# Raw rows turned on arrival, the norm's factor applied at eviction, and the first loads reordered

## The chip, the cores and the metric

The kernel runs as one program on one core of a Trainium2 chip. The core has a matrix engine (TensorE, PE in the profile), a vector engine (VectorE, DVE), a scalar engine (ScalarE, ACT), a general engine (GpSimd, POOL) and a queue engine (SyncE, SP) that only issues transfers. Each engine runs its own list of instructions in order and waits on semaphores that the others raise. The metric is the device time of one execution in microseconds (us). Three runs of the kernel before took 1082.08, 1082.17 and 1083.73 us: a median of 1082.17.

## The reference, cut to what matters

One layer of a decoder over 512 prompt rows and 64 sample rows (8 requests of 8 tokens) of width 1024: a combined input projection that feeds retention and dilated window attention, cross-attention into a memory, and a mixture of 32 experts. The change lies in the first step alone, the normed input projection:

```
def rmsnorm(x, g):
    y = x * rsqrt(mean(x * x, axis=-1, keepdims=True) + EPS)
    return y * g

h = rmsnorm(x, g_mix)          # x: 576 rows of 1024
z = h @ w_in                   # w_in: 1024 x 3584
q_r, k_r, v_r, g_r, q_a, k_a, v_a = split(z, 7)   # seven blocks of 512 columns
```

The factor `rsqrt(...)` is one number for each row, and so commutes with the product: `(r * x * g) @ w = r * ((x * g) @ w)`. The gain `g` is one number for each column of `x`, and has to be put on ahead of the product.

## The kernel before

**Stages.** The program is a row of stages, each a block in which all engines have their part: `load_constants`, `project_in`, `mix`, `project_middle`, `cross_attend`, `project_back`, `route`, `experts`. A block ends when all engines have come to its end. The change touches the first two and the helper `dense` that `project_in` is made of; the other calls of `dense` have no norm, and keep their order.

**`load_constants`.** SP issues the transfers of the rows `x` (five tiles: four of 128 rows, one of 64; 512 KB each, 256 KB the last) and of the first two blocks of weights (2 MB each) in the order x0, x1, w0, x2, x3, x4, w1. ACT issues 17 constants, the first two of which are the identity matrix `ident` and the gain `g_mix`; these two have a semaphore of their own (`first_in`).

**`dense` with a norm.** For each row tile n: ACT squares the rows and sums them (L224), POOL makes the factor `rstd` from the sum (L208 and L211), ACT writes the rows times the factor into `in_normed` (L227), PE turns them with eight transposes into PSUM banks 4 and 5 (`turn`, L342), and DVE puts the gain on while it stores them in `ht` (`scale_rows`, L288, two halves). Then `ht` is split into a high part `in_hth`, which ACT makes (L241), and a rest `in_htl`, which DVE makes (L298). Each block of weights is split the same way, in four parts of 128x1024: `in_wh` on ACT (L235) and `in_wl` on DVE (L304).

**`product(k)`** with k = 5 b + n is block b of the weights for row tile n: 24 matmuls of 128x512 (L362 to L364: high by high, high by rest, rest by high, for eight chunks c); the sample tile needs 16 (L359, L360). At n = 0 it waits for part c/2 of the split weights at every second chunk. ACT then evicts the bank into `z` (`store`, L456), and in block 0 takes an exponential of it too (L462). Block b may be loaded over block b-2 once all five products of block b-2 are done.

**Order.** PE's list in block 0 is turn 0, turn 1, product 0, turn 2, product 1, turn 3, product 2, turn 4, product 3, product 4. The retention's work of later blocks hangs on products by number (`hooks`). DVE waits for the other 15 constants (`constants_in`) in its first hook, behind block 0's splits.

Of the kernel before, what the change touches and what calls it, by code (L numbers as in the profile page):

```python
# [137 lines left out]
class Weights:  # L138
# [3 lines left out]
    def __init__(self, nc, m, name, blocks, at, hi_at):  # L142
        self.blocks, self.sent = blocks, 0
        self.w = [m.at(f"{name}_w{i}", at[i], [C8, 512]) for i in range(2)]
        self.lo = [m.at(f"{name}_wl{i}", at[i], [C8, 512], F32R) for i in range(2)]
        self.hi = [m.at(f"{name}_wh{i}", hi_at[i], [C8, 512], F32R) for i in range(2)]
        self.loaded = [nc.alloc_semaphore(name=f"{name}_w_loaded{i}") for i in range(2)]

# [7 lines left out]
def dense(nc, m, name, src, weights, tiles, store, hooks={}, gain=None, widths=None, junk_at=None, arrived=None, later=None, few_from=None):  # L156
# [21 lines left out]
    sq_done, var_done, rstd_done, xs_done = s("sq_done"), s("var_done"), s("rstd_done"), s("xs_done")  # L178
# [9 lines left out]
    if normed:  # L188
        junk = [m.at(f"{name}_normed{i}", junk_at + 1024 * i, [D]) for i in range(2)]
    full = lambda n: slice(n * P, (n + 1) * P)  # L190

    with nc.Block() as block:
        @block.sync
        def _(sp):
            for b in range(weights.sent, nb):
                if b >= 2:
                    sp.wait_ge(mm_done, (b - 1) * nt)
                weights.load(sp)
            if later is not None:
                later(sp, mm_done)  # L200

        @block.gpsimd
        def _(pool):
            if normed:
                for n in range(nt):
                    r = widths[n]
                    pool.wait_ge(sq_done, n + 1)
                    pool.tensor_scalar(m.stat[:r, 8 + n:9 + n], m.stat[:r, n:n + 1], 1.0 / D, EPS,  # L208
                                       ALU.mult, ALU.add).then_inc(var_done, 1)
                    pool.wait_ge(var_done, n + 1)  # L210
                    pool.tensor_tensor(m.stat[:r, 16 + n:17 + n], m.stat[:r, 8 + n:9 + n],  # L211
                                       m.neghalf[:r, 0:1], ALU.pow).then_inc(rstd_done, 1)
            if "gpsimd" in hooks:
                hooks["gpsimd"](pool)

        @block.scalar
        def _(act):
# [12 lines left out]
            def split_w(b):  # L230
                act.wait_ge(loaded[b % 2], 16 * (b // 2 + 1))
                if b >= 2:
                    act.wait_ge(mm_done, (b - 1) * nt)
                for i in range(PARTS):
                    act.activation(wh[b % 2][:, part(i)], w[b % 2][:, part(i)], ACT.Copy).then_inc(wh_done, 1)  # L235
# [18 lines left out]
            if normed:  # L254
                norm(0)
                norm(1)
            split_rows(0)
            split_w(0)
            split_rows(1)
            if normed:  # L260
                for n in range(2, min(4, nt)):
                    norm(n)
            for n in range(2, nt):
                split_rows(n)
                if n == nt - 1:
                    split_w(1)
                finish(n - 2)
                if normed and n + 2 < nt:
                    norm(n + 2)
            if nt == 2:  # L270
                split_w(1)
# [8 lines left out]
        def _(dve):  # L280
            if normed and arrived is not None:
                arrived(dve, 0)
# [18 lines left out]
            def split_w(b):  # L301
                for i in range(PARTS):
# [3 lines left out]

            if normed:
                scale_rows(0)
                scale_rows(1)
            split_rows(0)  # L310
            split_w(0)
            for n in range(1, nt):
                if normed and n >= 2:
                    scale_rows(n)
                split_rows(n)
            for b in range(nb):
                if b + 1 < nb:
                    split_w(b + 1)
# [11 lines left out]
        def _(pe):  # L330
            if normed and arrived is not None:
                arrived(pe, 0)
# [12 lines left out]
            def product(k):  # L345
# [7 lines left out]
                for c in range(C8):  # L353
                    if n == 0 and c * PARTS % C8 == 0:
# [14 lines left out]
            if normed:  # L369
                for n in range(nt):  # L370
                    turn(n)
                    if n:
                        product(n - 1)
                product(nt - 1)
            for k in range(nt if normed else 0, nb * nt):
# [3 lines left out]


def load_constants(nc, m, a):

    with nc.Block() as block:
        zeroed = m.sem("neghalf_set")

        @block.sync
        def _(sp):
            xp = a["x_prompt"].rearrange("a (t p) d -> p (a t) d", p=P)
            for t in range(NT - 1):
                sp.dma_start(m.x[:, t, :], xp[:, t, :]).then_inc(m.rows_in[t], 16)  # L390
                if t == 1:
                    m.w_in.load(sp)
            sp.dma_start(m.x[:NS, NT - 1, :], a["x_sample"].rearrange("b i d -> (b i) d")).then_inc(m.rows_in[NT - 1], 16)
            m.w_in.load(sp)

        @block.scalar
        def _(act):
            for n, (dst, src) in enumerate(m.constant_loads):
                act.dma_start(dst, src).then_inc(m.first_in if n < 2 else m.constants_in, 16)

        @block.vector
        def _(dve):
            dve.memset(m.neghalf[:], -0.5).then_inc(zeroed, 1)


def project_in(nc, m, a):
# [41 lines left out]
    def store(act, bank, b, t):  # L448
# [7 lines left out]
        return act.activation(z[ZB[b]][:rows(t), t, :], bank[:rows(t), :], ACT.Copy)  # L456
# [286 lines left out]
    def arrived(eng, n):  # L743
        if eng is nc.scalar:
            eng.wait_ge(m.rows_in[n], 16)
        else:
            eng.wait_ge(m.first_in, 32)

    def later(sp, mm_done):
# [15 lines left out]
        for e in range(2):  # L765
# [5 lines left out]
          {"scalar": scalar, "vector": vector, "gpsimd": gpsimd, "tensor": tensor, "stored": in_stored.append},  # L771
# [1904 lines left out]
def trunk_step(nc, a):  # L2676

    with ExitStack() as ctx:
# [35 lines left out]
        m.rows_in = [nc.alloc_semaphore(name=f"token_rows{t}_in") for t in range(NT)]  # L2714
        m.first_in = nc.alloc_semaphore(name="first_constants_in")
# [12 lines left out]
        stages = (load_constants, project_in, mix, project_middle,  # L2728
# [95 lines left out]
```

## Time and profile before

| | |
|---|---|
| median of three runs | 1082.17 us |
| span of the profiled execution, first to last instruction | 1078.8 us |
| what lies around the span, against the median | 3.4 us |
| PE, DVE, ACT busy in the span | 878.4, 523.3, 352.8 us |
| first matmul of a product | 25.18 us |
| end of block 0's products, about | 55.4 us |
| end of the last load of expert weights | 1035.6 us |

The profile gives one execution: times in it count from the first instruction. The execution's own time is its span and what lies around it; no other time of that one execution is given, so the 3.4 us are the difference to the median of the runs. A row of the timeline has the start, the duration, the engine, the line, what is written and read, and in square brackets how long the engine had stood idle and what released it. `x8` behind a row means eight instructions merged into one row. `PEq`, `SPq` and so on are the queues that feed an engine. Back-to-back matmuls overlap, so that their pace is the distance between two starts, not a duration.

### The profile page before, as it was taken

The numbers are of one execution on the slowest core, as the hardware profiler recorded it, in microseconds if no ns is written. First come the engines' busy times: TensorE is split into PE (matmuls) and PEld (weight loads), VectorE is DVE, ScalarE is ACT, GpSimd is POOL, SyncE is SP. The second block draws the span as 40 slices with busy tenths as digits, with TensorE's granted clock in tenths as the row PEclk, the third lists the DMA queues.
The fourth block names the chain that finished last, engine by engine and source line by source line (L and its number), as shares of the span: only waits on it lengthen the run. The fifth ranks groups of instructions, "written<-read, shape, count | busy, mean of one in ns | idle before, by whom it ended". The sixth has DMA issues, their size and how long they took to land. (4 is left out here: it accounts for less than half of the span.)

```text
span 1078.8 us, 14366 instructions
## 1 busy us (share of the span) xinstructions
PE 878.4 (81%) x5695; PEld 622.6 (58%) x5695; DVE 523.3 (49%) x867; ACT 352.8 (33%) x641; POOL 130.4 (12%) x152
## 2 busy tenths in 40 slices
PE   2989999997888776799899678889629997778790
PEld 1877888886665554688788557668524443223230
DVE  2557537674556654554736465552453333132335
ACT  4633313323445644555733234353200110010010
POOL 0100005370000000002403100000001111110100
PEclk9999999999899988899999799989758999898895
DMA  8022221539799766803342235754466999999957
GB/s 273 1 78 79 78 75 44 176 123 271 233 274 285 243 177 210 327 1 117 118 156 78 78 121 211 288 193 187 156 276 243 418 419 421 421 420 420 420 215 271
DMA packets 80135, 231.86 MB, mean 215 GB/s; under 512 B 23105, under 2 KB 23745, under 8 KB 65601
## 3 DMA queue, kind: packets, MB, share of 16 engines
q1 hardware_dynamic: 68784, 219.61, 56.1%
q0 software_dynamic: 4608, 9.45, 2.3%
q10 hardware_dynamic: 6672, 1.85, 0.8%
q8 instruction: 47, 0.77, 0.3%
q14 instruction: 24, 0.19, 0.1%
HBM read 219.47 MB, written 18.74 MB: 221 GB/s over the span
## 5 line engine op out<-in xcount | busy, mean ns | idle before, releaser
L2406 PE MATMUL bank<-gate_up,slot_rows_t 128*64 128x512 f32 x512 | 128.3, 658 | 26.1 <-DMA gate_up<-w_exp_up 24.2
L2406 PEld LDWEIGHTS bank<-gate_up,slot_rows_t 128*64 128x64 f32 x512 | 42.2, 151 | 110.0 <-issue 77.9
L2611 DVE TENSOR_TENSOR slot_rows_t<-bank,g_moe 128x512 f32<-128x512 f32 x32 | 20.7, 686 | 150.2 <-PE bank L2400 150.2
L362 PE MATMUL bank<-in_wh,in_hth 128*128 128x512 f32 x224 | 90.2, 403 | 3.1 <-DVE in_wl L304 3.1
L363 PE MATMUL bank<-in_wl,in_hth 128*128 128x512 f32 x224 | 88.4, 395 | 0.0
L364 PE MATMUL bank<-in_wh,in_htl 128*128 128x512 f32 x224 | 88.2, 394 | 0.0
L1378 PE MATMUL bank<-mid_wh,mid_hth 128*128 128x512 f32 x160 | 63.5, 397 | 5.5 <-DVE mid_wl L1544 5.5
L2420 PE MATMUL bank<-down,hidden_t 128*64 128x512 f32 x256 | 58.5, 597 | 8.4 <-issue 7.3
L2564 ACT ACTIVATE swish<-bank 128x256 f32<-128x256 f32 x16 | 6.1, 384 | 176.3 <-PE bank L2406 176.3
L1379 PE MATMUL bank<-mid_wl,mid_hth 128*128 128x512 f32 x160 | 62.8, 393 | 0.0
L943 PE MATMUL bank<-ident,k_half 128*128 128x128 f32 x320 | 45.0, 294 | 14.1 <-ACT window_k_t L1071 9.2
L943 PEld LDWEIGHTS bank<-ident,k_half 128*128 128x128 f32 x320 | 38.0, 150 | 23.7 <-ACT window_k_t L1071 10.9
L1381 PE MATMUL bank<-mid_wh,mid_htl 128*128 128x512 f32 x128 | 50.4, 394 | 0.0
L362 PEld LDWEIGHTS bank<-in_wh,in_hth 128*128 128x128 f32 x224 | 42.8, 191 | 12.7 <-issue 3.5
L364 PEld LDWEIGHTS bank<-in_wh,in_htl 128*128 128x128 f32 x224 | 42.7, 191 | 9.2
L363 PEld LDWEIGHTS bank<-in_wl,in_hth 128*128 128x128 f32 x224 | 42.8, 191 | 8.5
L304 DVE TENSOR_TENSOR in_wl<-in_w,in_wh 128x1024 fp32r<-128x1024 f32 x28 | 32.4, 1220 | 20.8 <-ACT in_wh L235 20.8
L2420 PEld LDWEIGHTS bank<-down,hidden_t 128*64 128x64 f32 x256 | 20.2, 136 | 35.6 <-issue 35.6
L1544 DVE TENSOR_TENSOR mid_wl<-mid_w,mid_wh 128x1024 fp32r<-128x1024 f32 x32 | 39.0, 1279 | 2.9 <-ACT mid_wh L1403 2.9
L456 ACT ACTIVATE z<-bank 128x512 f32<-128x512 f32 (+1 forms) x35 | 20.4, 588 | 56.9 <-PE bank L364 47.4
L1378 PEld LDWEIGHTS bank<-mid_wh,mid_hth 128*128 128x128 f32 x160 | 30.4, 190 | 11.8 <-issue 5.7
L2353 POOL DMA_INDIRECT slot_rows<-moe_rows_dram,slot_token x16 | 16.5, 1028 | 152.3 <-PE bank L2400 117.7
(363 smaller groups left out, 1837.0 us busy)
## 6 DMA issues: line engine op xcount, KB each, us to landing
gate_up<-w_exp_gate SPq DMA_DIRECT2D x32, 1024.0 KB, 22.4
gate_up<-w_exp_up SPq DMA_DIRECT2D x32, 1024.0 KB, 24.7
down<-w_exp_down SPq DMA_DIRECT2D x32, 1024.0 KB, 23.5
in_w<-w_in SPq DMA_DIRECT2D x7, 2048.0 KB, 8.0
k_half<-cache_win_k SPq DMA_DIRECT2D x48, 256.0 KB, 5.0
v_half<-cache_win_v SPq DMA_DIRECT2D x48, 256.0 KB, 4.5
k_half<-cache_win_k SPq DMA_DIRECT2D x8, 1024.0 KB, 10.3
v_half<-cache_win_v SPq DMA_DIRECT2D x8, 1024.0 KB, 8.7
```

The source lines that it names most:

```text
L304: dve.tensor_tensor(wl[b % 2][:, part(i)], w[b % 2][:, part(i)], wh[b % 2][:, part(i)].bitcast(F32), ALU.subtract).then_inc(wl_done, 1)
L362: pe.matmul(o, hi, wh[b % 2][:, c, :], start=(c == 0), stop=False)
L363: pe.matmul(o, hi, wl[b % 2][:, c, :], start=False, stop=False)
L364: last = pe.matmul(o, lo, wh[b % 2][:, c, :], start=False, stop=(c == C8 - 1))
L943: last = pe.transpose(m.bank[KEY_BANK[c]][:, q * P:(q + 1) * P], win.k[part][:, c % HC, q * P:(q + 1) * P], m.ident[:, :])
L1378: pe.matmul(o, hi, wh[:, c, :], start=(c == 0), stop=False)
L1379: last = pe.matmul(o, hi, wl[:, c, :], start=False, stop=(sampled(k) and c == C8 - 1))
L1381: last = pe.matmul(o, lo, wh[:, c, :], start=False, stop=(c == C8 - 1))
L1544: dve.tensor_tensor(M.lo[b][:, part(i)], M.w[b][:, part(i)], M.hi[b][:, part(i)].bitcast(F32), ALU.subtract).then_inc(wl_done, 1)
L2406: last = pe.matmul(bank[64 * h:64 * h + 64, :], B.xt[k % 2][:, c, 64 * h:64 * h + 64], B.gu[k % 3][h][:, :, c, :], start=(c == 0), stop=(c ...
L2420: last = pe.matmul(m.bank[4 + j][64 * h:64 * h + 64, :], B.hidt[n % 2][:, k, 64 * h:64 * h + 64], B.dn[n % 3][h][:, k, 512 * j:512 * j + 5 ...
L2611: dve.tensor_tensor(B.xt[k % 2][:, 4 * j:4 * j + 4, :], four(m.bank[j][:]), over(m.g_moe[:, 4 * j:4 * j + 4], P), ALU.mult).then_inc(xt_ev, 1)
```

## The change

Rows are turned as they come from memory: `turn` reads `x` and waits for the row tile's own semaphore (and at n = 0 for `first_in`), not for the norm. ACT's scaled copy (L227) is gone; its square stays. The factor is put on at the eviction, as a per-row `scale` operand of `store`, in all seven blocks (35 evictions); in block 0 the eviction waits for `rstd`. Turn n+1 stands inside product n of block 0, ahead of chunk 2. The stage `load_constants` is gone as a block. SP now issues x0, two halves of w0 (1 MB each, with a semaphore each), x1, x2, x3, x4, w1, and then the other 15 constants; ACT issues only `ident` and `g_mix`. ACT splits w0 ahead of the square of tile 1, and w1's first parts are split between the row tiles.

ACT, start of the program; before:

```order
L399 DMA causal<-c_causal 128x128
L399 DMA causal_s<-c_causal_s 128x64
L383 UNCONDITIONAL_BRANCH
L216 UNCONDITIONAL_BRANCH
L224 ACT_TABLE_LOAD
L224 ACTIVATE in_normed_220,stat<-x 128x1024
L227 ACTIVATE in_normed_220<-x,stat 128x1024
L224 ACTIVATE in_normed_221,stat<-x 128x1024
L227 ACTIVATE in_normed_221<-x,stat 128x1024
L241 ACTIVATE in_hth<-ht 128x8x128
L235 ACTIVATE in_wh_100<-in_w_96 128x1024 x4
```

ACT, start of the program to the split of tile 2's rows; now:

```order
L736 DMA g_mix<-g_mix 128x8
L232 ACT_TABLE_LOAD
L232 ACTIVATE in_squared_174,stat<-x 128x1024
L249 ACTIVATE in_hth<-ht 128x8x128
L243 ACTIVATE in_wh_100<-in_w_96 128x1024 x4
L232 ACTIVATE in_squared_175,stat<-x 128x1024
L249 ACTIVATE in_hth<-ht 128x8x128
L232 ACTIVATE in_squared_174,stat<-x 128x1024
L441 ACTIVATE z_53<-bank,stat 128x512
L447 ACTIVATE z_51<-z_53 128x512
L249 ACTIVATE in_hth<-ht 128x8x128
L243 ACTIVATE in_wh_101<-in_w_97 128x1024
```

The fifteen constants and a block's end are gone from ACT's list, both scaled copies too, and the split of w0 (`in_w_96` into `in_wh_100`) stands two activations behind the start; the eviction (L441) now reads `stat`, and one part of w1 (`in_w_97`) is split right behind tile 2's rows.

PE, from the start into product 0; before:

```order
L342 MATMUL bank<-ident,in_normed_220 128x128 x8
L342 MATMUL bank<-ident,in_normed_221 128x128 x8
L362 MATMUL bank<-in_wh_100,in_hth 128x512
L363 MATMUL bank<-in_wl_98,in_hth 128x512
L364 MATMUL bank<-in_wh_100,in_htl 128x512
```

The same place now:

```order
L354 MATMUL bank<-ident,x 128x128 x8
L376 MATMUL bank<-in_wh_100,in_hth 128x512
L377 MATMUL bank<-in_wl_98,in_hth 128x512
L378 MATMUL bank<-in_wh_100,in_htl 128x512
L376 MATMUL bank<-in_wh_100,in_hth 128x512
L377 MATMUL bank<-in_wl_98,in_hth 128x512
L378 MATMUL bank<-in_wh_100,in_htl 128x512
L354 MATMUL bank<-ident,x 128x128 x8
L376 MATMUL bank<-in_wh_100,in_hth 128x512
```

The second turn has moved from ahead of product 0 to behind its sixth matmul, and turns read `x`.

The core of the diff:

```diff
+    def load_first(self, eng):
+        for j, sem in enumerate((self.begun, self.loaded[0])):
+            c = slice(j * C8 // 2, (j + 1) * C8 // 2)
+            eng.dma_start(self.w[0][:, c], self.blocks[0][:, c]).then_inc(sem, 16)
+        self.sent += 1
...
             def norm(n):
                 r = widths[n]
-                if arrived is not None:
-                    arrived(act, n)
-                if n >= 2:
-                    act.wait_ge(turned, 2 * (n - 1))
+                arrived(act, n)
                 act.activation(junk[n % 2][:r, :], src[:r, n, :], ACT.Square,
                                accum_out=m.stat[:r, n:n + 1]).then_inc(sq_done, 1)
-                act.wait_ge(rstd_done, n + 1)
-                act.activation(junk[n % 2][:r, :], src[:r, n, :], ACT.Copy,
-                               scale=m.stat[:r, 16 + n:17 + n]).then_inc(xs_done, 1)
...
+                if normed and b == 0:
+                    act.wait_ge(rstd_done, n + 1)
                 store(act, bank_of(k), b, n).then_inc(stored, 1)
...
             if normed:
+                hooks["scalar_first"](act)
                 norm(0)
+                split_rows(0)
+                split_w(0)
                 norm(1)
...
+                split_rows(1)
+                for n in range(2, nt):
                     norm(n)
+                    finish(n - 2)
+                    split_rows(n)
+                    split_w(1, (n - 2,) if n < nt - 1 else range(n - 2, PARTS))
...
             def turn(n):
                 r = widths[n]
-                pe.wait_ge(xs_done, n + 1)
-                rows_ = junk[n % 2][:r, :].rearrange("n (p c) -> n c p", c=C8)
+                arrived(pe, n)
+                rows_ = src[:r, n, :].rearrange("n (p c) -> n c p", c=C8)
...
                 for c in range(C8):
+                    if normed and b == 0 and c == 2 and n + 1 < nt:
+                        turn(n + 1)
...
-        return act.activation(z[ZB[b]][:rows(t), t, :], bank[:rows(t), :], ACT.Copy)
+        return act.activation(z[ZB[b]][:rows(t), t, :], bank[:rows(t), :], ACT.Copy, scale=m.stat[:rows(t), 16 + t:17 + t])
...
     def arrived(eng, n):
-        if eng is nc.scalar:
+        if eng is not nc.vector:
             eng.wait_ge(m.rows_in[n], 16)
-        else:
+        if n == 0 and eng is not nc.scalar:
             eng.wait_ge(m.first_in, 32)
+
+    def scalar_first(act):
+        for dst, src in m.constant_loads[:2]:
+            act.dma_start(dst, src).then_inc(m.first_in, 16)
+
+    def sync_first(sp):
+        xp = a["x_prompt"].rearrange("a (t p) d -> p (a t) d", p=P)
+        for t in range(NT - 1):
+            sp.dma_start(m.x[:, t, :], xp[:, t, :]).then_inc(m.rows_in[t], 16)
+            if t == 0:
+                m.w_in.load_first(sp)
+        sp.dma_start(m.x[:NS, NT - 1, :], a["x_sample"].rearrange("b i d -> (b i) d")).then_inc(m.rows_in[NT - 1], 16)
+        m.w_in.load(sp)
+        for dst, src in m.constant_loads[2:]:
+            sp.dma_start(dst, src).then_inc(m.constants_in, 16)
```

## Rows read from the trace of the kernel before

**Rows 1.** Busy time by stage: PE, PEld, DVE, ACT, POOL; then clock, DMA share, GB/s.

```profile
100.00:150.00 50.00, 48.21 (x294) 40.17 (x296) 23.57 (x26) 13.29 (x25) 2.03 (x2) 1.00 0.12 43
150.00:200.00 50.00, 50.00 (x363) 42.51 (x364) 32.70 (x54) 14.44 (x23) 17.67 (x16) 1.00 0.23 66
```

**Rows 2.** Timeline, all engines, from the end of ACT's issues to the first product.

```profile
12.33 1.28 ACT L224 ACT_TABLE_LOAD   x1 [12.33 <-PEq L383]
...
17.03 1.94 PE L342 MATMUL bank<-ident,in_normed 128*128 128x128 f32 x8 [17.03 <-ACT in_normed L227]
...
18.23 1.47 DVE L288 TENSOR_TENSOR ht<-bank,g_mix 128x512 f32<-128x512 f32 x2 [17.34 <-PE bank L342]
...
19.92 1.04 ACT L241 ACTIVATE in_hth<-ht 128x1024 fp32r<-128x1024 f32 x1
...
20.87 3.88 ACT L235 ACTIVATE in_wh<-in_w 128x1024 fp32r<-128x1024 f32 x4
...
22.68 1.22 DVE L298 TENSOR_TENSOR in_htl<-ht,in_hth 128x1024 fp32r<-128x1024 f32 x1
23.82 4.62 DVE L304 TENSOR_TENSOR in_wl<-in_w,in_wh 128x1024 fp32r<-128x1024 f32 x4
...
25.18 0.76 PE L362 MATMUL bank<-in_wh,in_hth 128*128 128x512 f32 x1 [3.14 <-DVE in_wl L304]
```

**Rows 3.** The chain of waits: the last load of expert weights.

```profile
1008.68 26.89 DMA gate_up<-w_exp_up
```

**Rows 4.** SP's own waits: total us, times, longest; expert loads.

```profile
SPq L2345 <- PE bank L2406: 37.9, 6, 12.2
```

**Rows 5.** DMA issues, us from issue to landing; issued from 0.7 and 1.2.

```profile
x<-x_prompt SPq DMA_DIRECT2D x1, 512.0 KB, 3.9
...
x<-x_prompt SPq DMA_DIRECT2D x2, 512.0 KB, 4.3
...
g_mix<-g_mix ACTq DMA_DIRECT2D x1, 4.0 KB, 5.0
```

**Rows 6.** Tile in_w: its three loads, issued from 55.6, 1.66 and 4.66.

```profile
DMA to landing us min/median/max: 7.9/13.6/21.8
```

**Rows 7.** One microsecond of the first loads, columns as in rows 1.

```profile
4.00:5.00 1.00, 0.00 (x0) 0.00 (x0) 0.00 (x0) 0.00 (x0) 0.00 (x0) 1.00 1.06 415
```

**Rows 8.** Timeline around turn 2, between products 0 and 1.

```profile
32.13 0.40 PE L364 MATMUL bank<-in_wh,in_htl 128*128 128x512 f32 x1
...
32.37 1.04 PE L342 MATMUL bank<-ident,in_normed 128*128 128x128 f32 x8
...
33.16 0.48 PE L362 MATMUL bank<-in_wh,in_hth 128*128 128x512 f32 x1
...
35.42 1.22 DVE L298 TENSOR_TENSOR in_htl<-ht,in_hth 128x1024 fp32r<-128x1024 f32 x1 [1.13 <-ACT in_hth L241]
```

**Rows 9.** Timeline of PE: slow matmuls, the stop in block 1, quick matmuls.

```profile
27.88 0.63 PE L362 MATMUL bank<-in_wh,in_hth 128*128 128x512 f32 x1
...
28.30 0.54 PE L363 MATMUL bank<-in_wl,in_hth 128*128 128x512 f32 x1
...
69.91 1.11 PE L619 MATMUL bank<-ident,z 128*128 128x128 f32 x4 [3.46 <-DVE z L519]
...
75.75 0.39 PE L364 MATMUL bank<-in_wh,in_htl 128*128 128x512 f32 x1
75.97 0.39 PE L362 MATMUL bank<-in_wh,in_hth 128*128 128x512 f32 x1
```

**Rows 10.** Costliest groups on the page: ACT's evictions; busy us, mean ns.

```profile
L456 ACT ACTIVATE z<-bank 128x512 f32<-128x512 f32 (+1 forms) x35 | 20.4, 588 | 56.9 <-PE bank L364 47.4
```

**Rows 11.** Instructions on the tile in_normed: ns min/median/max, first and last start.

```profile
L224 ACT ACTIVATE in_normed<-x x5: 1039/1042/1056, 13.6 to 36.4; 128x1024 f32<-128x1024 f32 x4, 64x1024 f32<-64x1024 f32 x1
...
L227 ACT ACTIVATE in_normed<-x,stat x5: 1147/1150/1161, 15.7 to 38.5; 128x1024 f32<-128x1024 f32 x4, 64x1024 f32<-64x1024 f32 x1
```

**Rows 12.** Timeline: PE's first instruction behind the input projection's end.

```profile
250.90 1.06 PE L892 MATMUL bank<-ident,z 128*128 128x128 f32 x8 [2.29 <-PEq L192]
```

More of the change, by code:

```diff
@@ L188, in dense @@
     if normed:
-        junk = [m.at(f"{name}_normed{i}", junk_at + 1024 * i, [D]) for i in range(2)]
+        junk = [m.at(f"{name}_squared{i}", junk_at + 1024 * i, [D]) for i in range(2)]
     full = lambda n: slice(n * P, (n + 1) * P)
@@ L219, in norm, with split_w @@
                 r = widths[n]
[L220 to L223 removed]
+                arrived(act, n)
                 act.activation(junk[n % 2][:r, :], src[:r, n, :], ACT.Square,
                                accum_out=m.stat[:r, n:n + 1]).then_inc(sq_done, 1)
[L226 to L231 removed]
+            def split_w(b, parts=range(PARTS)):
                 if b >= 2:
                     act.wait_ge(mm_done, (b - 1) * nt)
[L234 removed]
+                for i in parts:
+                    if normed and b == 0 and i < PARTS // 2:
+                        act.wait_ge(weights.begun, 16)
+                    else:
+                        act.wait_ge(loaded[b % 2], 16 * (b // 2 + 1))
                     act.activation(wh[b % 2][:, part(i)], w[b % 2][:, part(i)], ACT.Copy).then_inc(wh_done, 1)
@@ L254, in _ @@
             if normed:
+                hooks["scalar_first"](act)
                 norm(0)
+                split_rows(0)
+                split_w(0)
                 norm(1)
[L257 to L261, printed above, removed]
-                    norm(n)
[L263 to L271, printed above, removed]
+                split_rows(1)
+                for n in range(2, nt):
+                    norm(n)
+                    finish(n - 2)
+                    split_rows(n)
+                    split_w(1, (n - 2,) if n < nt - 1 else range(n - 2, PARTS))
+            else:
+                split_rows(0)
+                split_w(0)
+                split_rows(1)
+                for n in range(2, nt):
+                    split_rows(n)
+                    if n == nt - 1:
+                        split_w(1)
+                    finish(n - 2)
             for k in range(nt - 2, nb * nt):
@@ L280, in _ @@
         def _(dve):
-            if normed and arrived is not None:
+            if normed:
+                hooks["vector_first"](dve)
                 arrived(dve, 0)
@@ L299, in split_rows, with split_w @@
                                   ALU.subtract).then_inc(htl_done, 1)
-            def split_w(b):
-                for i in range(PARTS):
+            def split_w(b, parts=range(PARTS)):
+                for i in parts:
                     dve.wait_ge(wh_done, PARTS * b + i + 1)
@@ L305, in split_w @@
                                       ALU.subtract).then_inc(wl_done, 1)
+            early = lambda n: (n - 2,) if normed and 2 <= n < nt - 1 else ()
             if normed:
                 scale_rows(0)
-                scale_rows(1)
             split_rows(0)
@@ L312, in _ @@
             for n in range(1, nt):
-                if normed and n >= 2:
+                if normed:
                     scale_rows(n)
                 split_rows(n)
+                split_w(1, early(n))
             for b in range(nb):
                 if b + 1 < nb:
-                    split_w(b + 1)
+                    split_w(b + 1, range(nt - 3, PARTS) if normed and b == 0 else range(PARTS))
                 for n in range(nt):
@@ L369, in _ @@
             if normed:
[L370 to L375, printed above, removed]
+                turn(0)
+            for k in range(nb * nt):
                 product(k)
@@ L378, in _ @@
                 hooks["tensor_end"](pe)
[L381 to L403, printed above, removed]
 def project_in(nc, m, a):
```

16 lines of the change are left out of this document (11 added, 5 removed).

## The prediction

> **What bounds the kernel now.** I read the busy time by stage first: from 100 to 200 us TensorE is busy 48.2 and 50.0 of every 50 us while ACT is busy 13 to 14 [rows 1]. So the input projection is TensorE's own stream, and every microsecond by which its first product starts earlier, with nothing lost behind it, is a microsecond at its end. Then the timeline of the first 25 us: TensorE does no product until 25.18 [rows 2]. Third, the chain of waits at the other end: the last thing before the combining of the experts' results is a load of expert weights that lands at 1008.68 + 26.89 = 1035.57 [rows 3]; that stage is bound by transfers. Its loads wait in SP's queue for TensorE to free their buffers [rows 4], so they are started by the work ahead of them, not by a clock of their own. An earlier first product should therefore come through to the end whole.
>
> The way to the first product is a chain: ACT issues its 17 constants, all engines meet at the block's end, and ACT's first own instruction starts at 12.33. Squares, factor and scaled copy follow, PE turns at 17.03, DVE stores both halves by 18.23 + 1.47 = 19.70, ACT splits the rows at 19.92 and the weights from 20.87, DVE comes to the rows' rest only at 22.68 (it first stores tile 1), to the weights' rest at 23.82, and 1.36 us later PE starts [rows 2]. Only one wait in it is for memory: the rows. The first tile lands at 0.75 + 3.9 = 4.65 us, `g_mix` at 1.2 + 5.0 = 6.2 us [rows 5].
>
> **The change part by part.**
>
> *The new start.* PE's turn 0 waits for x0 (4.65) and for both first constants (6.2): it starts at about 6.35, the later of the two and 0.15 for the semaphore. From there I lay out the same operations by the durations of [rows 2]. DVE has stored both halves 2.67 us later (17.03 to 19.70): 9.0. ACT's table load of 1.28 and the square of tile 0 are long over. ACT splits the rows at 9.1 and, at its pace of 0.95, the weights from 10.1 on, parts done at 11.1, 12.0, 13.0 and 13.9. DVE makes the rows' rest at 10.3 and the weights' rest from 11.45 on, in four steps of 1.15. PE starts 1.36 later: 12.8. Against 25.18 that is **12.4 us earlier**.
>
> *What that start asks of memory.* The first half of w0 has to be there at 10.1, the second at 12.0, x1 when turn 1 comes. Three bounds: the transfers at their best moved 415 GB/s [rows 7]; a block of 2 MB alone, at 55.6 us, took 7.9 us to land; and w0, among the constants, took 13.6, from 1.66 to 15.3 [rows 6]. The two first row tiles landed 4.3 us after issue in the mean, one of them 3.9, so the other 4.7, at about 5.9 [rows 5]; so w0's own 2.1 MB flowed from 5.9 to 15.3, at 223 GB/s. Behind x0 at 4.65 the first half (1.05 MB) thus lands between 7.2 and 9.4, the second between 9.7 and 14.1, x1 (0.52 MB) between 11.0 and 16.4. The first half is in time at either end. Of the second, PE needs the third part only behind turn 1 and six more matmuls, near 18, and ACT and DVE need 2.2 us for a part: in time at either end. For the rest I take the quick end, since the fifteen constants that shared the way with w0 now stand behind w1.
>
> The Trainium skill, in "DMA: Bandwidth & Descriptors", section "Queues, rings and completion order", says that each transfer engine takes turns between the queues that have work for it, packet by packet. By that rule the constants in ACT's queue took their turns from w0 whatever their size, and 7.9 us is the price without them; by the 13.6 us alone the weights would be slow of themselves. The sum is the same by either; it bears on the first rival's chance.
>
> *Turn 1 inside product 0.* Before, two turns lay ahead of the first product and three among the products; now one and four. A turn among quick products costs the distance from the matmul ahead of it to the one behind, 33.16 - 32.13 = 1.03, less the usual 0.23: **0.8 us** [rows 8]. This is paid once more than before.
>
> *The pace.* PE's matmuls start 0.42 us apart until 28.30 and 0.23 apart later (27.88 to 28.30; 75.75 to 75.97) [rows 9]: 512 columns at the lower level of 1.2 GHz and near the upper of 2.4. The 3.1 us from 25.18 on were thus run at about half pace, for 1.5 us of loss. The new start has the same short turn and a pause ahead of it, and I cost the slow stretch the same: no difference.
>
> *Does block 0 flow?* From the start of a turn to the end of the rows' rest for its product take 35.42 + 1.22 - 32.37 = 4.27 us [rows 8]. The turn now stands behind six matmuls, so 18 remain: 18 x 0.23 + 0.8 = 4.9 us of cover. Slack 0.6 us, with ACT free: its eviction (0.59 [rows 10]) and the exponential of the same size come in the first 1.3 us of a product, the split of the rows 2 us behind the start. In product 0 DVE is busy with the weights until 16.0, and turn 1 is only half through by then. So products follow each other: starts at 12.8, 20.4, 26.7, 33.0, 39.3, end of block 0 near 43. ACT comes to the first part of w1 at about 24.7. By the quick rate w1's last byte (6.0 MB behind x0) lands at 19.2, by the slow one at 31.7.
>
> *The evictions.* The scaled copy cost 1150 ns where the square without a scale operand cost 1042 [rows 11], so 35 evictions cost at most 35 x 0.11 = 3.8 us more of ACT's time, at least nothing. ACT is idle for two thirds of the projection [rows 1], with three or four banks to evict into. On the path stands the last one, behind the last product: PE waits 2.29 us for the block's end there [rows 12]. I take 0.1.
>
> *Moved at no cost.* The square stays, off the path: its factor is needed at the first eviction, near 20.4. SP's 15 issues of constants end near 16 us at the 0.7 each that ACT took for 17 (12.33 / 17 [rows 2]), and SP's next task comes at 43. DVE asks for the constants behind w1's split, near 39; these, under 1 MB, are there by 36 even at the slow rate behind w1. The stop of 3.46 us in block 1 [rows 9] hangs on block 0's end, through w2's load, its split and DVE's weighting, and moves with it.
>
> **The sum.** 12.4 - 0.8 - 0.1 = 11.5 us. The profiled span becomes 1078.8 - 11.5 = 1067.3; with the 3.4 us around it against the median of the runs (1082.17) that is 1070.7.
>
> **The rivals.**
> 1. *Memory late.* At the slow rate x1 comes at 16.4 instead of 15.4, and w1 at 31.7 when ACT, whose list is strict, has stood at it since 24.7; behind it are tile 3's square, an eviction, an exponential and tile 3's split (1.2 + 1.2 + 1.1), then DVE's 1.2: product 3 starts at 37 instead of 33. Cost 1 + 4: 1075.7. For it: 223 GB/s were measured. Against: w1 itself landed at 4.66 + 21.8 = 26.5 with the constants sharing the way [rows 6], and now has less ahead of it.
> 2. *The gain is given back.* If the expert loads, which end last, started by something that doesn't move, the time would stay 1082.2. Against: SP's waits for TensorE in that stage [rows 4], and no early transfer that the change leaves in place.
> 3. *Slower: PE stays at the lower level through block 0.* Turns split the products and every product hangs on a 0.6 us slack. If the short stops kept the clock at 1.2 GHz, the 112 matmuls of block 0 would run at 0.42 instead of 0.23: 112 x 0.19 = 21.3, less the 1.5 already paid: 19.8 us, so 1090.5. It decides from about 11.5 / 0.19 = 60 slow matmuls on. For it: behind the 3.46 us stop at 69.91 the four transposes take 1.11 us [rows 9], where eight among quick matmuls take 1.04 [rows 8]. Against: the turns among products in block 0 now bring no stop and no slow matmul [rows 8]. The Trainium skill, "TensorE: Matmul & The Clock Gate", section "HAM oscillation", has it that waits between short groups of matmuls put the array back to half clock again and again. By that rule the time is this rival's; that turns keep the array busy speaks for the forecast.
> 4. *The change doesn't reach so far*: PE's first turn waits longer than 6.35, say for `ident` and `g_mix` behind the first half of w0 (9.4 at the slow rate). Then all shifts by 3: 1073.7.
>
> **How the numbers follow.** Forecast 0.74 (own range 1068.5 to 1072.5: 1.3 us less if `g_mix` lands with x0, 1.8 more for evictions on the path or a missed slack), rival 4 0.07, rival 1 0.10, rival 2 0.04, rival 3 0.04; 0.01 for more gain than the forecast's range. Within 0.2% (2.2 us) counts as no change, about what runs of this kernel can tell apart. Faster 0.92, same 0.04, slower 0.04. The range from 1067.5 to 1075 holds the forecast and rival 4 and ends short of rival 1's full price.
>
> **What would show it.** Right: the first turn near 6.3, the first product near 12.8, no wait of PE inside block 0, block 0's end near 43, the last expert load landing near 1024. Wrong: a first product past 15 (start), a stop before products 1 to 3 with ACT waiting for `in_w` (rival 1), 0.42 pace past 17 us (rival 3), or block 0 early and the end not (rival 2).

## The result, and the profile after

The changed kernel takes **1076.14 us**, the median of seven runs (1072.88 to 1077.82). The kernel before took 1083.73 us in the seven runs beside it (1077.62 to 1085.5). The ratio is 0.9932, with a 95% interval of 0.9911 to 0.9953: faster, by some 7.6 us instead of the 11.5 forecast. The time lies 1.1 us above the upper end of the range. The profiled execution of the changed kernel has a span of 1075.2 us and took 1077.01 in all, so 1.8 us lie around a span.

The start came out as it was laid out. The timeline of the changed kernel from the first turn to the first product, the rows that answer to [rows 2]:

```profile
6.47 1.94 PE L354 MATMUL bank<-ident,x 128*128 128x128 f32 x8 [6.47 <-DMA g_mix<-g_mix]
...
9.18 1.06 ACT L249 ACTIVATE in_hth<-ht 128x1024 fp32r<-128x1024 f32 x1 [3.17 <-DVE ht L302]
10.14 3.88 ACT L243 ACTIVATE in_wh<-in_w 128x1024 fp32r<-128x1024 f32 x4
10.27 1.23 DVE L312 TENSOR_TENSOR in_htl<-ht,in_hth 128x1024 fp32r<-128x1024 f32 x1 [1.12 <-ACT in_hth L249]
...
11.41 4.62 DVE L318 TENSOR_TENSOR in_wl<-in_w,in_wh 128x1024 fp32r<-128x1024 f32 x4
...
12.78 0.77 PE L376 MATMUL bank<-in_wh,in_hth 128*128 128x512 f32 x1 [4.36 <-DVE in_wl L318]
```

The first turn starts at 6.47 (forecast 6.35), released by `g_mix`; the first product at 12.78 (12.8). PE has no wait inside block 0. Its last matmul and the first of block 1:

```profile
44.03 0.39 PE L374 MATMUL bank<-in_wl,in_hth 128*128 128x512 f32 x1
44.26 0.39 PE L376 MATMUL bank<-in_wh,in_hth 128*128 128x512 f32 x1
```

Block 1 starts at 44.26. In the trace of before it starts at 55.40, so at this place the change is 11.1 us ahead. Then the lead shrinks. PE's two stops in the projection, in blocks 1 and 2, and its first instruction behind the projection, where it stands still a third time:

```profile
59.14 1.11 PE L604 MATMUL bank<-ident,z 128*128 128x128 f32 x4 [3.83 <-DVE z L504]
...
92.96 1.11 PE L604 MATMUL bank<-ident,z 128*128 128x128 f32 x4 [3.01 <-DVE z L504]
...
244.95 1.26 PE L896 MATMUL bank<-ident,z 128*128 128x128 f32 x8 [2.39 <-PEq L200]
```

The first stop answers to the one in [rows 9], 3.46 us before; the last row answers to [rows 12], where the same instruction starts at 250.90. The lead is 6.0 us there, so 5.2 of the 11.1 are lost between 44 and 245 us. The second stop has this row in the trace of before:

```profile
101.79 0.66 PE L619 MATMUL bank<-ident,z 128*128 128x128 f32 x4 [2.28 <-DVE z L519]
```

Both stops are longer after the change, by 0.37 and 0.73 us. And the four transposes behind the second stop took 0.66 us before and take 1.11 now: TensorE runs at its lower level there. The stretches show it; columns as in [rows 1], the granted clock third from the end. The changed kernel around its two stops:

```profile
55.00:58.00 3.00, 0.30 (x2) 0.00 (x0) 3.00 (x4) 2.80 (x4) 0.00 (x0) 0.99 0.00 0
58.00:61.40 3.40, 2.26 (x8) 1.98 (x9) 3.37 (x4) 0.60 (x1) 0.00 (x0) 0.50 0.02 5
61.40:64.80 3.40, 3.40 (x10) 2.63 (x9) 3.33 (x4) 0.00 (x0) 0.00 (x0) 0.50 0.00 0
64.80:68.00 3.20, 3.20 (x17) 2.59 (x16) 0.06 (x1) 0.03 (x1) 0.00 (x0) 1.00 0.00 0
92.00:99.00 7.00, 6.04 (x17) 4.91 (x18) 6.58 (x7) 0.60 (x1) 0.00 (x0) 0.51 0.01 2
```

The kernel before, around its two stops:

```profile
69.50:73.00 3.50, 3.10 (x10) 2.61 (x11) 3.47 (x3) 0.60 (x1) 0.00 (x0) 0.51 0.02 5
73.00:76.00 3.00, 3.00 (x15) 2.44 (x14) 2.56 (x4) 0.00 (x0) 0.00 (x0) 1.00 0.00 0
...
99.00:106.00 7.00, 4.72 (x24) 3.63 (x23) 6.97 (x6) 2.15 (x5) 0.00 (x0) 1.00 0.01 2
```

In the changed kernel the clock is at 0.50, the lower level of 1.2 GHz, for 6.8 us behind each stop: 13.6 us in all. Before it is there for 3.4 us, behind the first stop alone. The slow stretches begin while PE still stands (it is busy for 2.26 us of 58.00 to 61.40), so PE is at work for some 11.6 of the 13.6 us, and before for 3.1 of the 3.4. These 8.5 us more at half pace cost 4.3 us of work. With the longer stops, 1.1 us together, that is 5.4 us, near the 5.2 by which the lead fell.

What holds up PE is the same chain in both kernels. PE has to turn weighted rows, those of q in block 1 and of k in block 2; DVE's weighting (L504) stands in its list behind the split of the next block's weights, and that split waits for the weights' load. DVE in block 1 of the changed kernel:

```profile
53.85 4.63 DVE L318 TENSOR_TENSOR in_wl<-in_w,in_wh 128x1024 fp32r<-128x1024 f32 x4 [8.00 <-ACT in_wh L243]
58.40 0.69 DVE L504 TENSOR_TENSOR z<-z,ret_wq 128x512 f32<-128x512 f32 x1
```

The load of w2 is issued at 44.45 here and at 55.59 before; the split starts 9.40 us later here and 9.02 before (64.61). These 0.38 us are the growth of the first stop.

Off the path, as forecast or nearly so, are the evictions. They answer to [rows 10]:

```profile
L441 ACT ACTIVATE z<-bank,stat 128x512 f32<-128x512 f32 (+1 forms) x35 | 23.6, 681 | 62.3 <-PE bank L378 52.8
```

Each takes 93 ns more (681 against 588). The end of the chain of waits, the row that answers to [rows 3]:

```profile
1004.14 26.88 DMA gate_up<-w_exp_up
```

The last load of expert weights lands at 1031.0, 4.6 us earlier than before and not the 11.5 of the forecast.

Between the projection and that load the lead doesn't stand still. At the third stop TensorE waits 2.39 us here and 2.29 before, for the block's end. Behind it the clock falls in the changed kernel (first row) and stays up in the kernel before (second row):

```profile
245.69:249.10 3.41, 3.41 (x18) 3.41 (x17) 1.31 (x2) 1.49 (x3) 0.17 (x1) 0.50 0.83 211
251.00:256.00 5.00, 5.00 (x46) 4.76 (x47) 2.81 (x5) 2.77 (x5) 0.81 (x1) 1.00 0.73 203
```

That takes the lead from 6.0 to 4.3 us at the first matmul on `ka_t` (254.06 against 258.34). Some 35 us on it is 8.1 us (the same activation on `probs` at 287.49 against 295.63): here the kernel before was the slower one. The changed kernel, and then the kernel before, over the same work:

```profile
254.00:287.00 33.00, 26.77 (x297) 20.18 (x298) 20.82 (x55) 16.55 (x46) 0.00 (x0) 0.95 0.88 264
258.00:295.00 37.00, 29.11 (x295) 22.42 (x296) 21.31 (x56) 16.76 (x46) 0.00 (x0) 0.86 0.84 262
```

At 683.65 against 687.94 the lead is 4.3 us again; just ahead of it the clock was 0.88 in the changed kernel (656 to 684 us) and 1.00 before (663 to 688). So in stages that the change doesn't touch the lead of these two single executions moves by nearly 4 us either way. What the change is worth is told by many runs, and where the gain goes by experiments.

### The profile page after: what moved, and what is told of

The parts are those of the page before. It is cut to its first block and busy times, and to the rows that moved or that the text cites. A ratio compares the mean times of both kernels' runs of the same rounds, so it can differ in the third digit from the quotient of the medians.

```text
span 1075.2 us, 14354 instructions
## 1 busy us (share of the span) xinstructions
PE 882.7 (82%) x5695; PEld 626.5 (58%) x5695; DVE 523.4 (49%) x867; ACT 350.7 (33%) x636; POOL 130.9 (12%) x152
## 5 line engine op out<-in xcount | busy, mean ns | idle before, releaser
L947 PE MATMUL bank<-ident,k_half 128*128 128x128 f32 x320 | 42.7, 284 | 12.3 <-ACT window_k_t L1075 9.2
L947 PEld LDWEIGHTS bank<-ident,k_half 128*128 128x128 f32 x320 | 35.9, 144 | 22.0 <-ACT window_k_t L1075 10.9
L441 ACT ACTIVATE z<-bank,stat 128x512 f32<-128x512 f32 (+1 forms) x35 | 23.6, 681 | 62.3 <-PE bank L378 52.8
```

The lines of the kernel that those rows point to most:

```text
L947: last = pe.transpose(m.bank[KEY_BANK[c]][:, q * P:(q + 1) * P], win.k[part][:, c % HC, q * P:(q + 1) * P], m.ident[:, :])
```

## The experiments

Three theories stand at the start. **A**: the missing gain is lost at PE's two stops in blocks 1 and 2 and in the slow clock behind them; its sharper form A1 says that it is the stops' growth that lengthens the slow stretches. **B**: the scaled evictions cost time on the path. **C**: the fifteen constants, now in SP's queue behind w1, slow the loads of w2 and w3, and so lengthen the stops. Medians are given with their range. Ratios are to runs of the kernel before taken beside the experiment, with a 95% interval. The kernel before had medians of 1081.34, 1082.04 and 1083.44 us beside the three groups of experiments (e1 to e4, e5 to e8, e9 to e12) and 1083.73 beside the changed kernel, so where a ratio and a difference of medians disagree, the ratio counts.

**Both stops filled, in the changed kernel and in the kernel before.** Matmuls on split weights, into a bank that is free there, are put ahead of PE's wait for the weighted rows, 14 at the first stop and 9 at the second; their results are not used.

```diff
             r = rows(t)
+            for c in range({0: 14, NT: 9}.get(i, 0)):
+                hi = m.w_in.hi[k // NT % 2]
+                pe.matmul(m.bank[SC[1]][:], hi[:, c % C8, 0:P], hi[:, c % C8, :], start=True, stop=True)
             pe.wait_ge(weighted, i + 1)
```

> The changed kernel with matmuls that fill TensorE's two stops in blocks 1 and 2 (14 and 9 of 128x512 into a bank not in use; the stops themselves stay as long). Theory A (the 4 us that are missing against the forecast are lost to the clock: it falls to 1.2 GHz behind these two stops, for 6.8 us each in the changed kernel's trace and for 3.4 us behind one of them in the trace before): the granted clock is 1.0 from 50 to 110 us and the time falls by up to 13.7 / 2 = 6.8 us, to 1069 to 1072. Theory B (the scaled evictions or the loads of the later blocks lengthen the chain that TensorE waits for): the fill changes nothing, 1076.

> The kernel before with the same fill. Theory A: in the trace before, one low stretch of 3.4 us went with these stops, so 1.7 us are to be had where that is typical, 1080 to 1082; and the difference to the changed kernel with the fill becomes the 11.2 us by which block 0 ends earlier. Theory B: nothing changes, 1083, and the difference of the two filled kernels stays at 7 to 8 us.

The changed kernel with filled stops: 1068.44 us (1067.21 to 1071.66), ratio 0.9885 (0.9859 to 0.9911). The kernel before with them: 1081.62 (1075.1 to 1086.7), ratio 0.9986 (0.9966 to 1.0005). The first with its filling (x14, busy, no use) and the transposes behind it:

```profile
55.79 3.33 PE L602 MATMUL bank<-in_wh 128*128 128x512 f32 x14
59.68 0.66 PE L607 MATMUL bank<-ident,z 128*128 128x128 f32 x4 [0.56 <-DVE z L504]
60.09 0.47 PE L376 MATMUL bank<-in_wh,in_hth 128*128 128x512 f32 x1
60.41 0.39 PE L377 MATMUL bank<-in_wl,in_hth 128*128 128x512 f32 x1
```

PE waits for the same rows as without the filling, but the transposes take 0.66 us instead of 1.11, and the clock never falls in this stretch, as the row of 50 to 110 us shows:

```profile
50.00:110.00 60.00, 58.23 (x277) 47.26 (x276) 41.41 (x39) 19.33 (x31) 2.08 (x2) 1.00 0.15 53
```

So in the changed kernel 5.1 us come back by the ratios (0.9932 to 0.9885; by the intervals 1.5 to 8.7) and 7.7 by the medians, without any useful work moved. In the kernel before it is 1.5 us by the ratio, not clear of noise. Between the two filled kernels the change is worth 1.0% by the ratios (10.9 us) and 13.2 us by the medians: around the 11.5 of the forecast. Theory A predicted this, theory B no change.

**The same with order instead of filling.** The split of w2 and w3 is moved behind the second product of the block ahead, on ACT and on DVE, so that DVE weights the rows of q and of k first. The edit is the same in both kernels, only that the kernel before calls plain `split_w(b + 1)` where the context line below has a range of parts:

```diff
+    late = lambda b: 2 if normed and b in (1, 2) else 0
...
-                if k % nt == 0 and nt <= k < (nb - 1) * nt:
+                if k % nt == late(k // nt) and nt <= k < (nb - 1) * nt:
                     split_w(k // nt + 1)
...
-                if b + 1 < nb:
+                if b + 1 < nb and not late(b):
                     split_w(b + 1, range(nt - 3, PARTS) if normed and b == 0 else range(PARTS))
                 for n in range(nt):
+                    if late(b) and n == late(b):
+                        split_w(b + 1)
```

> The changed kernel with the split of the weights of blocks 2 and 3 (ACT's and DVE's) put behind the second product of the block ahead, instead of ahead of the first, so that DVE weights the retention's rows before it waits for a load. Theory A: both stops (3.83 and 3.01 us) go, and the low clock behind them with them: 6.8 + up to 6.8 us, 1063 to 1069. Theory B: only the stops go, 6.8 us, 1069.

> The kernel before with the same reordering. Theory A: its stops (3.46 and 2.28 us) go and the low clock behind them: 5.7 + 1.7 or more, 1074 to 1077; the difference to the changed kernel so reordered is 11 to 12 us. Theory B: 5.7 us, 1077 to 1078, and the difference stays at 7 to 8.

The changed kernel reordered: **1063.0 us** (1062.29 to 1067.12), ratio 0.9826 (0.98 to 0.9852), the fastest kernel of this study. The kernel before reordered: 1075.12 (1072.15 to 1076.93), 0.9934 (0.9908 to 0.996). The stretch from 50 to 110 us in the changed kernel, and then in the reordered one:

```profile
50.00:110.00 60.00, 53.15 (x229) 42.71 (x228) 36.79 (x36) 18.71 (x30) 2.09 (x2) 0.89 0.13 48
```

```profile
50.00:110.00 60.00, 60.00 (x287) 48.73 (x286) 43.21 (x41) 22.00 (x36) 4.12 (x4) 1.00 0.23 80
```

In the reordered kernel PE is busy for the whole of it and the clock never falls; the kernel before reordered shows the same (60.00 us busy, 1.00). The difference that the change makes is 12.1 us here (11.8 by the ratios). So with the stops out of the way the change brings the forecast's full sum, in two ways of removing them, and theory A holds. By the intervals each pair's difference is known to about 4 us, so either pair alone would not separate 11 from the 7.4 of the kernels with stops; that the two agree, and that the changed kernel's trace loses 5.2 us of its lead at the same place, carries it.

**Shorter stops in the changed kernel, longer ones in the kernel before.** These try A1. The first fills with `{0: 2, NT: 4}` instead of `{0: 14, NT: 9}`, so that the stops have about the lengths of the kernel before. The second lets DVE write zeros into a scratch row ahead of the weightings:

```diff
         link, r = chain[0], rows(t)
+        for lo, hi in {NT: [(640, 1024)], 2 * NT: [(0, 320), (320, 640)]}.get(k, ()):
+            dve.memset(m.scr[:, lo:hi], 0.0)
```

> The changed kernel with only 2 and 4 filling matmuls (0.46 and 0.92 us) at the two stops of blocks 1 and 2, so that TensorE stands still there about as long as in the kernel before (3.4 and 2.1 us instead of 3.83 and 3.01). Theory A1 (it is the longer stops that keep the clock low for longer): the low stretches shrink to those of the kernel before, and the time is 1069 to 1071. Theory A2 (the length of the stops within this bound doesn't matter; by chance or by what was run ahead of them the clock falls): 1074 to 1076, as the changed kernel.

> The kernel before with VectorE held up by memsets of a scratch tile ahead of the weighting, 0.37 us in block 1 and 0.66 us in block 2, so that its two stops are as long as those of the changed kernel (3.8 and 3.0 us instead of 3.46 and 2.28). Theory A1: the clock falls for 6.8 us behind each, and the time rises by 1.0 for the stops and 3 to 5 for the clock, to 1086 to 1088. Theory A2: 1.0 us alone, 1083.

With shorter stops the changed kernel took 1074.49 (1068.45 to 1081.49, twelve runs), 0.9937 (0.9915 to 0.9959): no different from the ratio without the edit. With longer stops the kernel before took 1085.83 (1084.19 to 1091.89), 1.0036 (1.0021 to 1.0052), or 3.8 us more. Its stretch from 50 to 110 us:

```profile
50.00:110.00 60.00, 52.74 (x230) 42.61 (x229) 40.32 (x41) 20.78 (x31) 2.08 (x2) 0.94 0.20 71
```

The same row of the kernel before:

```profile
50.00:110.00 60.00, 54.26 (x245) 44.06 (x244) 39.60 (x38) 21.38 (x33) 2.08 (x2) 0.97 0.20 71
```

Its granted clock is 0.97, so a second slow stretch came with the longer stops. What the stops (gaps of PE) and the slow stretches behind them were in each trace, in us:

| trace | stop in block 1, slow | stop in block 2, slow |
|---|---|---|
| before | 3.46, 3.4 | 2.28, none |
| before, longer stops | 4.11, 3.4 | 3.15, 3.4 |
| changed | 3.83, 6.8 | 3.01, 6.8 |
| changed, shorter stops | 3.36, 6.8 | 2.17, none |
| changed, evictions unscaled (below) | 3.72, 3.4 | 3.12, 3.4 |
| changed, constants on ACT (below) | 3.75, 6.8 | 3.13, 6.8 |
| changed, first stop filled (below) | filled, none | 3.15, 3.4 |
| changed, second stop filled (below) | 3.75, 6.8 | filled, none |
| changed, rows normed first (below) | 3.77, 6.8 | 2.95, 3.4 |
| changed, first weights whole (below) | 3.95, 6.8 | 3.07, 6.8 |

The second stop alone would bear A1 out: behind 2.28 and 2.17 us the clock stayed up, behind 2.95 to 3.15 it fell. The others don't. Behind the first stop, at 3.36 to 4.11 us, it fell for 3.4 us or for 6.8, and not by length. Behind the third, at the projection's end, it fell at 2.29 us in the kernel before with longer stops and stayed up at 2.29 us in the kernel before. And one trace of the shortened kernel doesn't speak for its twelve runs, which scatter over 13 us. A1 is at most half borne out: longer stops made the kernel before slower by 3.8 us, of which the stops' own growth is 1.5, but length alone sets neither whether the clock falls nor how long it stays down, and shortening gave the changed kernel nothing that can be told from its scatter.

**One stop filled.** `{0: 14}` alone, and `{NT: 9}` alone, in the changed kernel.

> The changed kernel with only the first stop (block 1) filled, by 14 matmuls. Theory A: the low clock behind the first stop goes, the one behind the second stays: half of the 7 us that both fills gave, 1071 to 1073. If one stop carried all of it: 1069 here or 1076.

> The changed kernel with only the second stop (block 2) filled, by 9 matmuls. Theory A: half of what both fills gave, 1071 to 1073. If one stop carried all of it: 1069 here or 1076.

The first filled: 1073.41 (1068.84 to 1078.12), 0.9896 (0.9856 to 0.9936). The second filled: 1073.4 (1069.29 to 1076.45), 0.9897 (0.9859 to 0.9935). Each gives 2.7 us by the medians and 3.8 to 3.9 by the ratios; both together gave 7.7 and 5.1. As the intervals overlap that of the changed kernel, neither is clear of noise alone. Nothing says that one stop carries it all.

**Evictions without the factor.** Blocks 1 to 6 leave it out, which leaves out that part of the norm.

```diff
+        if b:
+            return act.activation(z[ZB[b]][:rows(t), t, :], bank[:rows(t), :], ACT.Copy)
```

> The changed kernel with the factor left out of the evictions of blocks 1 to 6, which are plain copies again (30 evictions; the outputs of these blocks lack the norm's factor). Theory A: an eviction is 0.1 us shorter, off the path; the stops change by 0.1 us, the time stays at 1075 to 1076. Theory B (the scaled evictions are on the path): 30 x 0.1 = 3 us, 1073.

1077.81 (1073.98 to 1079.19), 0.9943 (0.9922 to 0.9964): not faster than with the factor. Theory B falls; the 93 ns an eviction stay hidden.

**The constants back on ACT.** All else of the change stays.

```diff
-        for dst, src in m.constant_loads[:2]:
-            act.dma_start(dst, src).then_inc(m.first_in, 16)
+        for n, (dst, src) in enumerate(m.constant_loads):
+            act.dma_start(dst, src).then_inc(m.first_in if n < 2 else m.constants_in, 16)
...
-        for dst, src in m.constant_loads[2:]:
-            sp.dma_start(dst, src).then_inc(m.constants_in, 16)
```

> The changed kernel with the other 15 constants issued by ACT again, behind ident and g_mix. All theories: ACT issues until 11.9, so table load, square and the rows' split come at 12 to 14.6, the weights' rest at 16.9 and the first product near 18.2, 5.4 us later than in the changed kernel: 1081 to 1082, if the rest is as there. Theory C (the constants in SP's own queue make the later loads of weights land later, 8.2 to 8.9 us after issue instead of 7.8 to 8.1, and so lengthen the stops): the loads of w2 and w3 land after 7.8 to 8.1 again, the second stop is 2.3 instead of 3.0, and the time is nearer to 1078. Without C the loads stay at 8.2 to 8.9.

1079.26 (1075.28 to 1084.15), 0.9968 (0.995 to 0.9986). PE's start in it:

```profile
6.46 1.94 PE L354 MATMUL bank<-ident,x 128*128 128x128 f32 x8 [6.46 <-DMA g_mix<-g_mix]
16.39 0.77 PE L376 MATMUL bank<-in_wh,in_hth 128*128 128x512 f32 x1 [7.99 <-DVE in_wl L318]
```

The first product comes 3.6 us later than in the changed kernel (5.4 were expected), the time 3.1 us by the medians and 3.9 by the ratios. That is what taking the constants off ACT is worth. The weights came later too: with the constants in ACT's queue beside them, w0's halves landed 7.9 us after issue in the mean against 7.6, and w1 20.1 against 16.8. The loads of w2 and w3 took 8.1 and 8.6 us, and the stops stay as long as in the changed kernel (table above): theory C falls.

**The rows normed first, in the new order.** The scaled copy is back ahead of the turn and the eviction has no factor; issues and splits stand as in the changed kernel.

```diff
...
+                act.wait_ge(rstd_done, n + 1)
+                act.activation(junk[n % 2][:r, :], src[:r, n, :], ACT.Copy,
+                               scale=m.stat[:r, 16 + n:17 + n]).then_inc(xs_done, 1)
...
-                arrived(pe, n)
-                rows_ = src[:r, n, :].rearrange("n (p c) -> n c p", c=C8)
+                if n == 0:
+                    arrived(pe, n)
+                pe.wait_ge(xs_done, n + 1)
+                rows_ = junk[n % 2][:r, :].rearrange("n (p c) -> n c p", c=C8)
...
```

> The changed kernel with the old way of the norm: ACT writes the rows times the factor, TensorE turns these, evictions are plain copies; the order of the loads and the split ahead of the second tile stay as changed. By the durations of the trace the first turn comes 1.8 us later (factor and scaled copy in its way), turn 1 inside product 0 waits about 2 more, since the second tile's square, factor and copy stand behind the split of the weights on ACT: 4 us in all, 1079 to 1080. So the raw rows would carry 4 of the 11 us, and the order of issues the rest.

1082.11 (1078.81 to 1084.62), 0.9981 (0.996 to 1.0003): a miss, it was expected nearer to the changed kernel. The group of PE's waits that shows why (total, times, longest), and the second of them, turn 1:

```profile
PE bank L361 <- ACT in_squared L237: 12.3, 4, 8.3
```

```profile
19.83 1.97 PE L361 MATMUL bank<-ident,in_squared 128*128 128x128 f32 x8 [2.29 <-ACT in_squared L237]
```

The longest of the four waits, 8.3 us, is the time ahead of the first turn. The first product starts at 14.64, 1.9 us later than in the changed kernel, as expected. The other three waits, 3.9 us together, are turns inside the products that now wait for ACT's copies. And the matmuls stay 0.42 us apart until 25.44, where in the changed kernel they are 0.23 apart from 17.32 on. So block 1 starts at 52.57, 8.3 us later; the expectation had priced 4, without the slow matmuls. In this order raw rows carry most of the gain (5.3 of 7.4 us by the ratios), since ACT's list holds the weights' split ahead of the later rows.

**The first weights whole.** w0 comes in one load of 2 MB with one semaphore.

```diff
...
             if t == 0:
-                m.w_in.load_first(sp)
+                m.w_in.load(sp)
```

> The changed kernel with the first block of weights loaded in one piece of 2 MB. In the changed kernel's trace the second half lands at 10.5 and ACT is free for the first part at 10.1: 0.3 us, no difference that can be measured, 1075 to 1077.

1074.45 (1070.81 to 1077.33), 0.9904 (0.9871 to 0.9938); the first product at 12.77, against 12.78 with halves. ACT's split of the whole w0 in this kernel:

```profile
10.31 2.95 ACT L240 ACTIVATE in_wh<-in_w 128x1024 fp32r<-128x1024 f32 x3 [1.21 <-DMA in_w<-w_in]
```

It starts at 10.31, where with halves it starts at 10.14. `g_mix` landed early in this execution and the first turn began at 5.34, so ACT waited 1.21 us for the weights here; with the turn at 6.47 it would have waited for hardly more than 0.1. The halves can bring a microsecond where the rows are early; in the time none is seen.

## Why the prediction was right in part and wrong in its size

**The new start: right.** First turn, splits and first product came within 0.15 us of the forecast, and by the same releasers. The weights were no limit: even whole, they were there at 10.31, at most 0.2 us late for it.

**Turn 1 and block 0: right, with one size off.** No product waits for its rows. Block 0 ended at 44.0. The forecast's "near 43" was less than its own sum gives (55.4 less 12.4 and plus 0.8 is 43.8); the rest, 0.5 us at block 1's start, is one size: turn 1 fell among the slow matmuls of the start, 0.43 us apart, where it took 1.5 us (from 15.04 to the next matmul at 17.01, less 0.43) and not the 0.8 of a turn among quick ones. The gain at that place was 11.1 us against 11.5.

**The evictions: right.** 93 ns each, hidden; taking the factor out gave nothing.

**The step that failed: "The stop of 3.46 us in block 1 [rows 9] hangs on block 0's end, through w2's load, its split and DVE's weighting, and moves with it."** The stop did move with block 0's end, and the chain was as told. But it was carried over as a fixed price, and the slow clock behind it was no term of the sum. Measured, the stops grew from 3.46 and 2.28 us to 3.83 and 3.01, and the slow stretches behind them from 3.4 us to 13.6. The second stop was not named at all; behind it the clock had not fallen in the trace of before. That took 5.2 us of the lead by the projection's end in the traces. Filling the stops gave back 5.1 us in the changed kernel by the ratios and 1.5, not clear of noise, in the kernel before; with the stops filled or reordered the change is worth 10.9 and 11.8 us.

**Rival 3: right in kind, at another place.** It had a short stop put TensorE at its lower level and priced it in block 0, by the turns. There the matmuls are 0.23 us apart from 17.3 on. The trace of before already showed the mechanism in the very row that the rival quoted, behind the stop at 69.91. The Trainium skill, "TensorE: Matmul & The Clock Gate", section "HAM oscillation", has pauses between groups of matmuls put the array back to half clock. These traces agree: the clock is 0.50 behind the stops of 3.46, 3.83 and 3.01 us, and stays at 1.00 behind the one of 2.28.

**Rivals 1, 2 and 4: did not come.** No wait of PE for memory in block 0; the expert stage took up what lead was left; the first turn was on time.

**The base.** The forecast took off from 1082.17, the median of three runs; the seven beside the changed kernel gave 1083.73. So of the 5.4 us by which the time lies above 1070.7, 1.6 are the base, and 3.9 are the gain that fell short. With 1.8 us around the span, the profiled execution of before took some 1080.6 us, a little under its median. The clock of all runs fits: the mean granted clock of the kernel before was 0.925 (65 runs) and of the changed kernel 0.920 (7 runs). As time at the lower level, twice the missing share of the span, that is 163 and 171 us, and 8 us at half pace are at most 4 us of time. With the stops reordered away it is 161 us before and 159 in the changed kernel: the surplus is gone with the stops.

**What stays open.** Why the stops are longer behind the change: the loads of w2 and w3 took 7.9 and 7.8 us before and 8.2 and 8.5 after, also with the constants back on ACT and with unscaled evictions, so neither causes it. And why a stop of about 3.4 to 4.1 us is followed by 3.4 us of low clock in one kernel and 6.8 in another, and one of 2.3 to 2.4 us by 3.4 or by none. The third stop was left in place in every experiment, so what it costs over many runs isn't known.

## What to carry to other kernels

A shift of a whole stage is not the same stage earlier: look for every place in it where TensorE stands still for microseconds, and give each a price both ways, with the clock behind it up and with it down. Where such a stop is a matter of order (here a split queued ahead of a short operation that TensorE waits for), moving it is worth more than the stop: in the changed kernel reordering gave 11.5 us by the ratios (13.1 by the medians), for stops of 6.8. And where an experiment takes out a stop, take it out of the kernel before as well, since only the pair tells what the change is worth by itself.

## What the runs showed of the hardware beyond that

Matmuls whose results nobody reads, put into two waits of TensorE, made the whole program 5.1 us faster by the ratios, since the products behind them ran at 2.4 GHz. One program scatters from run to run by up to 13 us (1068.45 to 1081.49 in twelve runs of the changed kernel with shorter stops). The two stops are not the whole cause of such scatter: the kernel before with both filled scatters by 11.6 us (1075.1 to 1086.7 in twelve runs), and its slowest execution, 1086.7 us, has a granted clock of 1.00 from 50 to 110 us. In the pair of traces above the clock of later stages moved the lead from 4.3 to 8.1 us, and back.
